# After each norm, the first projection job on TensorE takes its steps in turn with the norm's later transposes

## The chip, the cores and the metric

The kernel runs on one core of one Trainium2 chip, in float32 with matmuls on split operands. The metric is the device time of one execution in microseconds (us). Before the change the median of 3 runs is 2691.1 us (2689.13 to 2691.26).

## The reference

Two transformer blocks on x of 512 tokens by 1024 features, one after the other:

```python
# block 1 (dilated attention, conv FFN)
h = rms_norm(x, mixer_norm)                       # norm 0
x = x + dilated_attention_mixer(h, attn_w_in, ...)  # h @ w_in first
h = rms_norm(x, ffn_norm)                         # norm 1
x = x + conv_ffn(h, w_up, conv_w, conv_b, w_down)   # h @ w_up first
# block 2 (three attentions, gates, 16 experts)
h = rmsnorm(x, attn_norm_g)                       # norm 2
m = rmsnorm(mem, mem_norm_g)                      # norm 3, 256 rows
proj = h @ w_in;  mk, mv = split(m @ w_mem_kv)
x = x + merged(diff, window and memory attention) @ w_out
x = x + expert_choice_ffn(rmsnorm(x, ffn_norm_g), ...)   # norm 4
out = rmsnorm(x, final_norm_g)
```

Norms 0 to 3 are each followed by a projection that needs the normed rows with features on the partitions.

## The kernel before

**Engines and order.** Each engine has its own instruction stream, written by hand in program order; semaphores are all that orders them. There is no scheduler. TensorE (PE) does matmuls and transposes, ScalarE (ACT) and VectorE (DVE) read PSUM, GpSimd (POOL) prepares weights, SyncE (SP) loads them.

**Numbers as pairs.** A float32 matmul is done as three fp32r matmuls on a high and a low part: high weight by high activation, high by low, low by high (L1307, L1308, L1309). The low part is the value less the high part. POOL makes the pair of each half chunk of weights (`w_hi` at L457, `w_lo` at L460) into two buffers, half i waiting until half i-2 is used up (`halves[i-2]`). PE takes a half with `take` (waits on `w_split`), and one half is one *job* of 24 matmuls, 128 output features by all tokens: `to_features`, eight k-blocks of three matmuls.

**A norm.** ACT squares and sums each token tile (L592), takes the square root (L594); DVE takes the reciprocal and scales the tile into `xn` (L879, counted by `n_xn`). When all tiles are there, PE transposes the eight feature blocks kb = 0 to 7, four 128x128 transposes each (two for the memory), in `norm_T` (L1346), counted by `n_tp`. ACT then writes the high part of block kb out of PSUM (`h_hi`, L602, counted by `n_evA`), DVE the low part (`h_lo`, L885, counted by `n_evD`). Four PSUM banks serve the blocks in turn, so block kb from 4 on waits until block kb - 4 has been written out by DVE. After the last transpose `norm_ready` waits for all eight blocks:

```python
def norm_ready(k):
    pe.wait_ge(n_evD, 8 * (k + 1))
```

and only then does the first job begin. The blocks use banks 0 to 3, and the first job writes bank 0. The first jobs: queries of attention group 0 after norm 0, the first FFN block after norm 1, `proj_T(16, ...)` after norm 2, `proj_T(1, ...)` for the memory keys (256 tokens, `mem_hi`, `mem_lo`) after norm 3. At norm 0 PE also transposes the vectors of gains (L1341) into bank 7 ahead of block 4; DVE copies them to `vec`, which the write-out needs. Norm 4 (router) has code of its own.

Of the kernel before, what the change touches and what calls it, by code (L numbers as in the profile page):

```python
# [15 lines left out]
S, D, P = 512, 1024, 128  # L16
TT, KT = S // P, D // P
# [5 lines left out]
MEM = 256  # L23
# [22 lines left out]
def build(nc, I, out):  # L46
# [3 lines left out]
    with ctx:  # L50
# [88 lines left out]
        vrow = ar(0, 4, P)  # L139
# [424 lines left out]
        def _(act):  # L564
# [31 lines left out]
            def norm_hi(k, dst, gain, ntok):  # L596

                for kb in range(KT):
                    act.wait_ge(n_tp, 8 * k + kb + 1)
                    if kb == 0 and k:  # L600
                        act.wait_ge(n_evD, 8 * k)
                    A(dst[:, kb, :], ps[:, kb % 4, 0:ntok], F.Copy, scale=vec[:, gain + kb:gain + kb + 1]).then_inc(n_evA, 1)  # L602

            def norm_out(k, dst, gain, ntok):

# [254 lines left out]
        def _(dve):  # L860
# [3 lines left out]
            def link(ins):  # L864

                n_[0] += 1
                ins.then_inc(dve_c, 1)
                dve.wait_ge(dve_c, n_[0])
# [12 lines left out]
            def norm_lo(k, dst, high, gain, ntok):  # L881

                for kb in range(KT):
                    dve.wait_ge(n_evA, 8 * k + kb + 1)
                    V.scalar_tensor_tensor(out=dst[:, kb, :], in0=ps[:, kb % 4, 0:ntok],  # L885
                                           scalar=vec[:, gain + kb:gain + kb + 1], in1=high[:, kb, :].bitcast(f32),
                                           op0=ALU.mult, op1=ALU.subtract).then_inc(n_evD, 1)

# [6 lines left out]

            norm(0, x, xn)
            dve.wait_ge(vec_ps, 1)
            link(V.tensor_copy(vec[:], ps[:, 7, 0:NVEC]))
            V.tensor_scalar(vec[:, QG:QG + 3], vec[:, QG:QG + 3], DH ** -0.5, None, ALU.mult)
            V.tensor_scalar(vec[:, SUBG:SUBG + 1], vec[:, SUBG:SUBG + 1], 0.8, None, ALU.mult).then_inc(vec_done, 1)  # L900
            dve.wait_ge(vec_done, 1)
# [390 lines left out]
        def _(pe):  # L1292
# [38 lines left out]
            def tile_of(v, k, t):  # L1331
                return v[:, k, t * P:(t + 1) * P]

            def norm_T(k, src, ntile):

                pe.wait_ge(n_xn, nbase[k + 1])
                for kb in range(KT):
                    if k == 0 and kb == 4:
                        pe.wait_ge(in_vec, 16 * 13)
                        for i, (c0, n) in enumerate(((0, 84), (84, 88), (172, 44), (216, 7))):  # L1340
                            last = nc.tensor.transpose(ps[:, 7, c0:c0 + n], vrow[0:n, i, :], ident[0:n, 0:n])  # L1341
                        last.then_inc(vec_ps, 1)
                    if kb >= 4:
                        pe.wait_ge(n_evD, 8 * k + kb - 3)
                    for t in range(ntile):
                        last = nc.tensor.transpose(ps[:, kb % 4, t * P:(t + 1) * P], src[:, t, kb * P:(kb + 1) * P], ident[:])  # L1346
                    last.then_inc(n_tp, 1)

            def norm_ready(k):
                pe.wait_ge(n_evD, 8 * (k + 1))  # L1350

            pe.wait_ge(consts, 1)
            norm_T(0, xn, TT)
            norm_ready(0)

            for g in range(GROUPS):
                if g:
                    pe.wait_ge(o_ev, 8 * g)
                for b in range(9):  # L1360
                    n = 8 * g + b
                    if b < 8:
                        if n >= 4:
                            pe.wait_ge(qk_done, n - 3)
                        to_features(ps[:, n % 4, :], (h_hi, h_lo)).then_inc(qk_ps, 1)
                    if b:
                        m = n - 1
                        pe.wait_ge(sq_done, m + 1)
                        if m >= 2:
                            pe.wait_ge(rt_done, m - 1)  # L1370
                        mm(ps[:, 6 + m % 2, :], mean64[:], sq[:, m % 2, :], start=True, stop=True).then_inc(ssq_ps, 1)

                def v_banks(t):
                    if t == 2:
                        pe.wait_ge(rt_done, 8 * (g + 1))

                to_tokens([ps[:, 4 + t, :] for t in range(TT)], tile_of if g == 0 else lambda v, k, t: v[:, k, t::4],
                          (h_hi, h_lo), KT, v_ps, v_banks)
                pe.wait_ge(qk_done, 8 * (g + 1))
                pe.wait_ge(v_ev, TT * (g + 1))  # L1380
                for u in range(UB[g], UB[g + 1] + 2):
                    if u < UB[g + 1]:
                        _, h, tiles = units[u]
                        keys = k1_odd[:, h // 2, :] if h % 2 else qk[:, 4 + h // 2, :]
                        if u - 3 >= UB[g]:
                            pe.wait_ge(sm_done, u - 2)
                        for i, t in enumerate(tiles):
                            q = qk[:, h // 2, t * P:(t + 1) * P]
                            if g == 0:
                                for s in range(2):  # L1390
                                    kb = max(t - 1 + s, 0)
                                    last = mm(ps[:, 4 + u % 3, (2 * i + s) * P:(2 * i + s + 1) * P], q,
                                              keys[:, kb * P:(kb + 1) * P], start=True, stop=True)
                            else:
                                last = mm(ps[:, 4 + u % 3, i * P:(i + 1) * P], q,
                                          keys[:, t * P:(t + 1) * P], start=True, stop=True)
                        last.then_inc(s_ps, 1)
                    m = u - 2
                    if m >= UB[g]:
                        _, h, tiles = units[m]  # L1400
                        r = slice(64 * (h % 2), 64 * (h % 2) + 64)
                        pe.wait_ge(pt_done, m + 1)
                        if 8 * g + h >= 2:
                            pe.wait_ge(o_ev, 8 * g + h - 1)
                        for i, t in enumerate(tiles):
                            o = ps[r, 2 + h % 2, t * P:(t + 1) * P]
                            if g == 0:
                                for s in range(2):
                                    kb = max(t - 1 + s, 0)
                                    last = mm(o, v1[:, kb, h * DH:(h + 1) * DH], pt1[:, m % 2, (2 * i + s) * P:(2 * i + s + 1) * P],  # L1410
                                              start=(s == 0), stop=(s == 1))
                            else:
                                last = mm(o, v1[:, t, h * DH:(h + 1) * DH], pt1[:, m % 2, i * P:(i + 1) * P], start=True, stop=True)
                        last.then_inc(pv_done, 1)
                    m = u - 1
                    if UB[g] <= m < UB[g + 1]:
                        pe.wait_ge(p_done, m + 1)
                        if m - 2 >= 0:
                            pe.wait_ge(pt_done, m - 1)
                        for i in range(4):  # L1420
                            last = nc.tensor.transpose(ps[:, m % 2, i * P:(i + 1) * P], sm[:, m % 3, i * P:(i + 1) * P], ident[:])
                        last.then_inc(t_ps, 1)
# [20 lines left out]
            pe.wait_ge(x1_done, 8)  # L1443

            norm_T(1, xn, TT)
            norm_ready(1)
            for j in range(FB):
                if j >= 2:
                    pe.wait_ge(conv_done, 4 * (j - 1))  # L1450
                for i in range(2):
                    to_features(ps[:, 2 * (j % 2) + i, :], (h_hi, h_lo)).then_inc(f_ps, 1)
            pe.wait_ge(conv_done, 4 * FB)
            for f in range(FB):
                w = take(1)
# [15 lines left out]
            def proj_T(nblk, h, ntok):  # L1471
                for b in range(nblk):
                    n, first = jobs
                    jobs[0] += 1
                    pj_bank_free(pe, n, first)
                    to_features(ps[:, (n - first) % 4, 0:ntok], h, ntok).then_inc(pj_ps, 1)
# [22 lines left out]
                    last.then_inc(pj_ps, 1)  # L1499

            pe.wait_ge(x2_done, 8)
            norm_T(2, xn, TT)
            norm_ready(2)
            proj_T(16, (h_hi, h_lo), S)
            proj_tok((h_hi, h_lo), TT, D)
            proj_tok((h_hi, h_lo), TT, 256)
            pj_all_done(pe, J_F1)
# [91 lines left out]
            pe.wait_ge(wO_ev, WA_H // 2)  # L1599
            pe.wait_ge(wpt_done, 48)  # L1600
            pj_all_done(pe, J_M)
            norm_T(3, memn, MEM // P)
            norm_ready(3)
            jobs[:] = [J_M, J_M]
            for h in range(8):
                proj_T(1, (mem_hi, mem_lo), MEM)
                pe.wait_ge(on_sq, h + 1)
                if h >= 2:
                    pe.wait_ge(on_rt, h - 1)
                mm(ps[:, 4 + h % 2, :], mean128[:], osq[:, h % 2, :], start=True, stop=True).then_inc(on_ps, 1)  # L1610
# [186 lines left out]
```

## Time and profile before

| | |
|---|---|
| median of 3 runs | 2691.1 us |
| the profiled execution, its own time | 2690.93 us |
| its span in the profile | 2689.1 us |
| PE busy | 2372.0 us (88%) |
| POOL busy | 1024.7 us (38%) |
| DVE busy | 948.9 us (35%) |
| ACT busy | 497.4 us (18%) |
| mean granted clock of PE | 0.966 |

### The profile page before, as it was taken

The page shows a single profiled execution, that of the slowest core. Times are in us where ns is not written, and L with a number is a line of the kernel's source. Part 1 is how long each engine was busy: PE and PEld are TensorE (multiplying, and loading weights), DVE is VectorE, ACT ScalarE, POOL GpSimd, SP SyncE. Part 2 cuts the span into 40 slices and gives each one's busy share as a digit, 9 for nine tenths or more (in the row PEclk, how much of TensorE's full clock was granted, in tenths as well). Part 3 has the DMA queues.
Part 4 walks back from the last instruction along what each step waited for, and adds up shares of the span by engine and source line. Part 5 has one row for each costly group of instructions (what it writes and reads, how often), then busy time and mean ns, then how long its engine had stood idle before and what let it go on. Part 6 is the DMA issues. An engine that isn't in the chain of part 4 may idle for free.

```text
span 2689.1 us, 27043 instructions
## 1 busy us (share of the span) xinstructions
PE 2372.0 (88%) x11244; PEld 1567.0 (58%) x11244; DVE 948.9 (35%) x1323; ACT 497.4 (18%) x1067; POOL 1024.7 (38%) x497
## 2 busy tenths in 40 slices
PE   5999968999999998898899997699988888888886
PEld 4778837888777865576678886533323232332322
DVE  4664664565111056665613453302110101111012
ACT  2324232111001034575311101000000000000001
POOL 5444605888777753443458886000000000000000
PEclk9999979999999999999999999699999999999999
DMA  4111201332222210111312225399999999999997
GB/s 142 65 48 48 91 4 48 103 101 95 93 94 80 94 63 32 47 33 51 107 63 94 95 94 208 144 417 418 417 418 417 418 417 417 417 416 417 418 417 285
DMA packets 172342, 527.43 MB, mean 196 GB/s; under 512 B 9955, under 2 KB 92092, under 8 KB 139452
## 3 DMA queue, kind: packets, MB, share of 16 engines
q1 hardware_dynamic: 169008, 521.17, 50.0%
q10 hardware_dynamic: 3211, 4.51, 0.5%
q8 instruction: 90, 1.47, 0.2%
q14 instruction: 33, 0.26, 0.0%
HBM read 523.56 MB, written 2.10 MB: 195 GB/s over the span
## 4 chain that ended last, share of the span: by engine, by line
PE 71%; DMA 13%; DVE 11%; ACT 2%; issue 2%; ACTq 0%; POOL 0%; SPq 0%; DVEq 0%; POOLq 0%
PE ps L1307 9%; PE ps L1308 9%; PE ps L1309 9%; PE ps L1767 8%; PE ps L1740 7%; DMA hT<-in_w_exp_up 5%; PE ps L1460 5%; DMA arena<-in_w_exp_up 4%; DMA ring<-in_w_exp_up 4%; PE ps L1323 3%; PE ps L1325 3%; PE ps L1324 3%; PE ps L1701 2%; PE ps L1725 1%; PE ps L1516 1%
## 5 line engine op out<-in xcount | busy, mean ns | idle before, releaser
L457 POOL TENSOR_TENSOR w_hi<-ring,one 128x1024 fp32r<-128x1024 f32 x208 | 403.2, 1939 | 525.4 <-PE ps L1309 283.7
L460 POOL TENSOR_TENSOR w_lo<-ring,w_hi 128x1024 fp32r<-128x1024 f32 x222 | 543.9, 2450 | 58.0 <-ACT w_hi L778 41.6
L1307 PE MATMUL ps<-h_hi,w_hi 128*128 128x512 f32 x864 | 345.5, 400 | 8.5 <-DVE h_lo L885 5.9
L1309 PE MATMUL ps<-h_hi,w_lo 128*128 128x512 f32 x864 | 337.1, 390 | 0.0
L1308 PE MATMUL ps<-h_lo,w_hi 128*128 128x512 f32 x864 | 337.1, 390 | 0.0
L552 POOL TENSOR_TENSOR arena<-arena 128x512 f32<-128x512 f32 x8 | 8.4, 1047 | 837.3 <-PE ps L1713 797.4
L1740 PE MATMUL ps<-ring,arena 128*64 128x512 f32 x944 | 212.6, 595 | 42.4 <-DMA ring<-in_w_exp_up 41.6
L1740 PE MATMUL ps<-arena 128*64 128x512 f32 x848 | 191.8, 595 | 40.0 <-DMA arena<-in_w_exp_up 40.0
L1307 PEld LDWEIGHTS ps<-h_hi,w_hi 128*128 128x128 f32 x864 | 162.6, 188 | 50.2 <-DVE h_lo L885 6.7
L1308 PEld LDWEIGHTS ps<-h_lo,w_hi 128*128 128x128 f32 x864 | 162.7, 188 | 36.7 <-issue 4.3
L1309 PEld LDWEIGHTS ps<-h_hi,w_lo 128*128 128x128 f32 x864 | 162.6, 188 | 34.3
L1740 PEld LDWEIGHTS ps<-ring,arena 128*64 128x64 f32 x944 | 71.4, 137 | 180.4 <-issue 179.2
L1740 PEld LDWEIGHTS ps<-arena 128*64 128x64 f32 x848 | 64.4, 137 | 164.3 <-issue 164.1
L1243 DVE TENSOR_TENSOR arena<-ps,arena 64x1024 f32<-64x1024 f32 x32 | 39.2, 1226 | 307.1 <-ACT arena L839 306.4
L839 ACT ACTIVATE arena<-ps 64x1024 f32<-64x1024 f32 x32 | 30.8, 1009 | 571.5 <-PE ps L1740 571.5
L1252 DVE TENSOR_TENSOR x<-ps,x 128x512 f32<-128x512 f32 x64 | 42.9, 689 | 259.3 <-PE ps L1725 258.9
L1767 PE MATMUL ps<-arena 128*64 128x512 f32 x528 | 122.3, 610 | 11.7 <-DVE arena L1274 11.7
L913 DVE RECIPROCAL arena<-arena 128x512 f32<-128x512 f32 x24 | 80.5, 3352 | 66.9 <-ACT arena L629 66.8
L1014 DVE SCALAR_TENSOR_TENSOR arena<-ps,vec,arena 128x511 f32<-128x511 f32 (+1 forms) x88 | 59.9, 743 | 110.9 <-ACT arena L668 110.9
L1767 PE MATMUL ps<-ring,arena 128*64 128x512 f32 x416 | 92.2, 593 | 5.5 <-DVE arena L1274 5.5
L1281 DVE COPY arena<-ps 64x512 f32<-64x512 f32 x16 | 11.1, 694 | 224.4 <-PE ps L1767 224.4
L1767 PEld LDWEIGHTS ps<-arena 128*64 128x64 f32 x528 | 37.7, 141 | 86.6 <-issue 72.1
(297 smaller groups left out, 3876.8 us busy)
## 6 DMA issues: line engine op xcount, KB each, us to landing
arena<-in_w_exp_down SPq DMA_DIRECT2D x66, 1024.0 KB, 20.0
ring<-in_w_exp_gate SPq DMA_DIRECT2D x59, 1024.0 KB, 24.0
ring<-in_w_exp_up SPq DMA_DIRECT2D x59, 1024.0 KB, 25.4
arena<-in_w_exp_gate SPq DMA_DIRECT2D x53, 1024.0 KB, 21.9
arena<-in_w_exp_up SPq DMA_DIRECT2D x53, 1024.0 KB, 23.3
ring<-in_w_exp_down SPq DMA_DIRECT2D x52, 1024.0 KB, 22.0
ring<-in_w_in SPq DMA_DIRECT2D x34, 1024.0 KB, 5.1
ring<-in_ffn_w_up SPq DMA_DIRECT2D x22, 1024.0 KB, 5.0
```

What stands on the lines that cost most here:

```text
L457: nc.gpsimd.tensor_tensor(hi, w, one[:].unsqueeze(2).to_broadcast(list(w.shape)), ALU.mult).then_inc(w_high, 1)
L460: nc.gpsimd.tensor_tensor(lo, w, hi.bitcast(f32), ALU.subtract).then_inc(w_split, 1)
L913: V.reciprocal(rr[:, n % 2, :], rt[:, n % 2, :]).then_inc(rr_done, 1)
L1307: mm(o, w[0][:, k, :], h[0][:, k, 0:ntok], start=(k == 0), stop=False)
L1308: mm(o, w[0][:, k, :], h[1][:, k, 0:ntok], start=False, stop=False)
L1309: last = mm(o, w[1][:, k, :], h[0][:, k, 0:ntok], start=False, stop=(k == KT - 1))
L1323: mm(o, hi, w[0][:, k - k0, :], start=(k == 0), stop=False)
L1324: mm(o, hi, w[1][:, k - k0, :], start=False, stop=False)
L1325: last = mm(o, lo, w[0][:, k - k0, :], start=False, stop=(k == nk - 1))
L1460: last = mm(ps[:, 2 * t + half, :], tile_of(a_, f, t), w_[:, 0, half * 512:half * 512 + 512], start=(f == 0 and a_ is act_hi and w_ is w[0 ...
L1740: last = mm(ps[64 * i:64 * i + 64, c, :], xeT[:, k, a * CAP:(a + 1) * CAP], w[:, c * 512:c * 512 + 512], start=(k == 0), stop=(k == KT - 1))
L1767: last = mm(ps[64 * half:64 * half + 64, 4, :], act_e[:, f, :], w[:, j * D + half * 512:j * D + half * 512 + 512], start=(f == 0), stop=(f ...
```

## The change

`norm_T` and `norm_ready` go. `norm_into` does the norm's transposes and the first job in one loop of twelve passes. Passes 0 to 3 transpose blocks 0 to 3. Pass kb from 4 on waits for block kb - 4 to be written out, transposes block kb (while there is one), and does the three matmuls of k-block kb - 4. The job's weights are taken ahead of the first transpose. The blocks' PSUM banks move from 0 to 3 to banks 4 to 7 (ACT L602, DVE L885, PE), since the job's output is in bank 0 meanwhile; the gain vectors' bank moves from 7 to 3. No instruction with work in it is added or removed. The four callers:

```diff
-                    A(dst[:, kb, :], ps[:, kb % 4, 0:ntok], F.Copy, scale=...).then_inc(n_evA, 1)
+                    A(dst[:, kb, :], ps[:, 4 + kb % 4, 0:ntok], F.Copy, scale=...).then_inc(n_evA, 1)
...
-                    V.scalar_tensor_tensor(out=dst[:, kb, :], in0=ps[:, kb % 4, 0:ntok],
+                    V.scalar_tensor_tensor(out=dst[:, kb, :], in0=ps[:, 4 + kb % 4, 0:ntok],
...
-            link(V.tensor_copy(vec[:], ps[:, 7, 0:NVEC]))
+            link(V.tensor_copy(vec[:], ps[:, 3, 0:NVEC]))
...
-            def norm_T(k, src, ntile):
-
+            def norm_into(o, k, src, ntile, h):
+
+                ntok = ntile * P
                 pe.wait_ge(n_xn, nbase[k + 1])
-                for kb in range(KT):
+                w = take(KT)
+                for kb in range(KT + 4):
                     if k == 0 and kb == 4:
                         pe.wait_ge(in_vec, 16 * 13)
...
-                            last = nc.tensor.transpose(ps[:, 7, c0:c0 + n], vrow[0:n, i, :], ident[0:n, 0:n])
+                            last = nc.tensor.transpose(ps[:, 3, c0:c0 + n], vrow[0:n, i, :], ident[0:n, 0:n])
                         last.then_inc(vec_ps, 1)
                     if kb >= 4:
                         pe.wait_ge(n_evD, 8 * k + kb - 3)
-                    for t in range(ntile):
-                        last = nc.tensor.transpose(ps[:, kb % 4, t * P:(t + 1) * P], src[:, t, kb * P:(kb + 1) * P], ident[:])
-                    last.then_inc(n_tp, 1)
-
-            def norm_ready(k):
-                pe.wait_ge(n_evD, 8 * (k + 1))
+                    if kb < KT:
+                        for t in range(ntile):
+                            last = nc.tensor.transpose(ps[:, 4 + kb % 4, t * P:(t + 1) * P], src[:, t, kb * P:(kb + 1) * P], ident[:])
+                        last.then_inc(n_tp, 1)
+                    if kb >= 4:
+                        c = kb - 4
+                        mm(o, w[0][:, c, :], h[0][:, c, 0:ntok], start=(c == 0), stop=False)
+                        mm(o, w[0][:, c, :], h[1][:, c, 0:ntok], start=False, stop=False)
+                        last = mm(o, w[1][:, c, :], h[0][:, c, 0:ntok], start=False, stop=(c == KT - 1))
+                return last
...
-            norm_T(0, xn, TT)
-            norm_ready(0)
...
+                        if n == 0:
+                            norm_into(ps[:, 0, :], 0, xn, TT, (h_hi, h_lo)).then_inc(qk_ps, 1)
...
-            norm_T(1, xn, TT)
-            norm_ready(1)
...
+                    if (j, i) == (0, 0):
+                        norm_into(ps[:, 0, :], 1, xn, TT, (h_hi, h_lo)).then_inc(f_ps, 1)
...
-            norm_T(2, xn, TT)
-            norm_ready(2)
-            proj_T(16, (h_hi, h_lo), S)
+            norm_into(ps[:, 0, :], 2, xn, TT, (h_hi, h_lo)).then_inc(pj_ps, 1)
+            jobs[:] = [1, 0]
+            proj_T(15, (h_hi, h_lo), S)
...
-            norm_T(3, memn, MEM // P)
-            norm_ready(3)
             jobs[:] = [J_M, J_M]
             for h in range(8):
-                proj_T(1, (mem_hi, mem_lo), MEM)
+                if h:
+                    proj_T(1, (mem_hi, mem_lo), MEM)
+                else:
+                    norm_into(ps[:, 0, 0:MEM], 3, memn, MEM // P, (mem_hi, mem_lo)).then_inc(pj_ps, 1)
+                    jobs[0] += 1
```

## Rows read from the trace of the kernel before

**Rows 1.** Page, part 2: busy tenths of PE and GB/s moved, 40 slices of 67.2 us.

```profile
PE   5999968999999998898899997699988888888886
...
GB/s 142 65 48 48 91 4 48 103 101 95 93 94 80 94 63 32 47 33 51 107 63 94 95 94 208 144 417 418 417 418 417 418 417 417 417 416 417 418 417 285
```

**Rows 2.** Line L885 (h_lo, mem_lo on DVE): who waited for it, us and times (first of its rows).

```profile
  PE ps L1307: 6.9, 4
```

**Rows 3.** Timeline of norm 1: start us, us, engine, line, operation, count, idle before.

```profile
428.97 5.87 PE L1346 MATMUL ps<-ident,arena 128*128 128x128 f32 x32 [7.21 <-DVE arena L879]
...
430.81 6.11 DVE L885 SCALAR_TENSOR_TENSOR h_lo<-ps,vec,h_hi 128x512 fp32r<-128x512 f32 x8 [1.99 <-ACT h_hi L602]
...
436.98 0.50 PE L1307 MATMUL ps<-h_hi,w_hi 128*128 128x512 f32 x1 [2.14 <-DVE h_lo L885]
...
442.57 0.39 PE L1307 MATMUL ps<-h_hi,w_hi 128*128 128x512 f32 x1
```

**Rows 4.** PE by stretch: length us, busy (instructions), granted clock, DMA share, GB/s.

```profile
428.97:433.20 4.23, 4.23 (x20) 0.50 0.00 0
433.40:436.90 3.50, 1.44 (x13) 1.00 0.00 0
...
811.04:815.50 4.46, 4.46 (x21) 0.50 0.25 84
...
819.10:822.30 3.20, 3.20 (x8) 0.50 0.12 29
...
1255.40:1259.10 3.70, 3.70 (x17) 0.50 0.00 0
```

**Rows 5.** Timeline of norm 2.

```profile
814.88 4.88 POOL L505 TENSOR_SCALAR arena<-arena 128x896 f32<-128x896 f32 x2
...
819.08 0.79 PE L1307 MATMUL ps<-h_hi,w_hi 128*128 128x512 f32 x1 [2.15 <-DVE h_lo L885]
...
820.52 0.63 PE L1307 MATMUL ps<-h_hi,w_hi 128*128 128x512 f32 x1
...
821.80 0.63 PE L1307 MATMUL ps<-h_hi,w_hi 128*128 128x512 f32 x1
...
826.19 0.39 PE L1307 MATMUL ps<-h_hi,w_hi 128*128 128x512 f32 x1
```

**Rows 6.** Timeline of norm 0 and the split of job 0's weights.

```profile
14.90 2.67 POOL L460 TENSOR_TENSOR w_lo<-ring,w_hi 128x1024 fp32r<-128x1024 f32 x1
...
29.90 3.48 PE L1346 MATMUL ps<-ident,arena 128*128 128x128 f32 x16 [2.33 <-DVE h_lo L885]
...
34.94 0.50 PE L1307 MATMUL ps<-h_hi,w_hi 128*128 128x512 f32 x1 [1.56 <-DVE h_lo L885]
...
40.52 0.39 PE L1307 MATMUL ps<-h_hi,w_hi 128*128 128x512 f32 x1
```

**Rows 7.** PE by stretch at norm 0, same columns as in rows 4.

```profile
30.40:30.60 0.20, 0.20 (x3) 0.75 0.00 0
...
33.80:34.00 0.20, 0.00 (x0) 0.71 0.00 0
```

**Rows 8.** Timeline of norm 3.

```profile
1250.57 3.71 PE L1346 MATMUL ps<-ident,arena 128*128 128x128 f32 x16 [4.24 <-DVE arena L879]
...
1255.37 0.58 PE L1307 MATMUL ps<-mem_hi,w_hi 128*128 128x256 f32 x1 [1.08 <-DVE mem_lo L885]
...
1259.59 0.28 PE L1309 MATMUL ps<-mem_hi,w_lo 128*128 128x256 f32 x1
...
1260.07 1.02 PE L1610 MATMUL ps<-arena,mean 128*128 128x512 f32 x2
```

**Rows 9.** Timeline of PE where transposes and matmuls alternate in the window attention.

```profile
1233.08 0.48 PE L1495 MATMUL ps<-h_hi,w_hi 128*128 128x512 f32 x1
1233.39 0.39 PE L1496 MATMUL ps<-h_lo,w_hi 128*128 128x512 f32 x1
...
1237.40 1.03 PE L1560 MATMUL ps<-ident,arena 128*128 128x128 f32 x8
```

More of the change, by code:

```diff
@@ L601, in norm_hi @@
                         act.wait_ge(n_evD, 8 * k)
-                    A(dst[:, kb, :], ps[:, kb % 4, 0:ntok], F.Copy, scale=vec[:, gain + kb:gain + kb + 1]).then_inc(n_evA, 1)
+                    A(dst[:, kb, :], ps[:, 4 + kb % 4, 0:ntok], F.Copy, scale=vec[:, gain + kb:gain + kb + 1]).then_inc(n_evA, 1)
             def norm_out(k, dst, gain, ntok):
@@ L1364, in _ @@
                             pe.wait_ge(qk_done, n - 3)
-                        to_features(ps[:, n % 4, :], (h_hi, h_lo)).then_inc(qk_ps, 1)
+                        if n == 0:
+                            norm_into(ps[:, 0, :], 0, xn, TT, (h_hi, h_lo)).then_inc(qk_ps, 1)
+                        else:
+                            to_features(ps[:, n % 4, :], (h_hi, h_lo)).then_inc(qk_ps, 1)
                     if b:
@@ L1451, in _ @@
                 for i in range(2):
-                    to_features(ps[:, 2 * (j % 2) + i, :], (h_hi, h_lo)).then_inc(f_ps, 1)
+                    if (j, i) == (0, 0):
+                        norm_into(ps[:, 0, :], 1, xn, TT, (h_hi, h_lo)).then_inc(f_ps, 1)
+                    else:
+                        to_features(ps[:, 2 * (j % 2) + i, :], (h_hi, h_lo)).then_inc(f_ps, 1)
             pe.wait_ge(conv_done, 4 * FB)
@@ L1601, in _ @@
             pj_all_done(pe, J_M)
-            norm_T(3, memn, MEM // P)
-            norm_ready(3)
             jobs[:] = [J_M, J_M]
             for h in range(8):
-                proj_T(1, (mem_hi, mem_lo), MEM)
+                if h:
+                    proj_T(1, (mem_hi, mem_lo), MEM)
+                else:
+                    norm_into(ps[:, 0, 0:MEM], 3, memn, MEM // P, (mem_hi, mem_lo)).then_inc(pj_ps, 1)
+                    jobs[0] += 1
                 pe.wait_ge(on_sq, h + 1)
```

## Prediction, made before the changed kernel was run

> **What bounds the kernel now.** I read the page's slices first, then the waits for the line that fills `h_lo`, then a timeline of each of the four norms with the granted clock beside it. The reader is to see in the slices that PE is nearly full up to about 1680 us, and that from then on the weights of the experts come in at 417 GB/s, slice after slice [rows 1]. So the first 1680 us are set by PE and by the short chains on which it waits, and the last 1000 us by loads that begin when PE reaches them. An earlier end of one PE job before that point therefore moves everything behind it by as much, unless another engine's own work comes in between; I come back to that. The waits of PE's first matmul for `h_lo` are 6.9 us in all, one at each of the norms 0 to 3 [rows 2]. That is 0.26% of the time: what can be won by filling them alone.
>
> **Norm 1, to see the pattern.** The 32 transposes begin at 428.97 and cover 5.87 us, the write-out of the eight blocks on DVE begins at 430.81 and takes 6.11 us (0.76 a block), PE stands still for 2.14 us, the first job's matmuls begin at 436.98 and the second job's at 442.57 [rows 3]. The job thus takes 5.59 us, 0.33 for its first matmul and 0.229 for each later one. The clock is 0.50 up to about 433.3 and 1.00 from there [rows 4]: 20 transposes lie in the slow part, 0.21 us each (4.23 us for 20), and 12 behind it in about 1.56 us, 0.13 each.
>
> **The change, part by part.**
>
> *Work.* The same 32 transposes and 24 matmuls (16 and 24 at norm 3) on PE, the same eight ACT and eight DVE instructions. Other banks cost nothing that a row shows: the reads have the same shapes. No DMA moves, and PE passes no queue.
>
> *The earlier take of the weights.* It stands ahead of all transposes now, so a late half chunk would hold those too. The tightest case is norm 0: POOL ends the half at 14.90 + 2.67 = 17.57, and the transposes begin after 23 us. At norm 2 POOL is in its mask work until 814.88 + 4.88 = 819.76 [rows 5], but the half for job 0 was made before that, and the next half (for job 2) can start only when job 0 is done, after 822 in my sum. Cost nothing, with more than 2 us of cover.
>
> *Waits inside the loop.* Pass kb waits for block kb - 4, which the transpose of block kb had to wait for anyway. New waits are those of passes 8 to 11, for blocks 4 to 7. From the end of a block's transposes to the end of its `h_lo` norm 1 shows 1.74 us (block 0: transposes end about 429.82, `h_lo` begins 430.81 and takes 0.76) [rows 3]. Behind the last transposes PE has the matmuls of k-blocks 3 to 6 to do before it needs block 7: 12 x 0.229 = 2.75 us. So the write-out is hidden with 1.0 us to spare, more where the clock is low. Behind PE's loop the second job is queued; it waits for nothing new.
>
> *Switching.* Seven more changes between transposes and matmuls at each norm. A matmul behind a short instruction of another kind took 1233.39 - 1233.08 = 0.31 us instead of 0.23, and eight transposes in a row behind matmuls 1.03 us, the same 0.13 each [rows 9]. So each run of matmuls that follows transposes costs 0.1 us, four in place of one: 0.3 us a norm. Bounds: nothing (the load of the weights hides), and 0.6 if the transposes behind a matmul pay as well.
>
> *Norm 1.* All of the moved matmuls fall behind 433.3, where the clock is full: 20 transposes, which come first in both orders but for one block, fill the slow part. Gain: 2.14 - 0.3 = **1.8 us**.
>
> *Norm 2.* Same gap, 2.15 us. But here, after the gap, the clock was 0.50 again from 819.1 to 822.4 [rows 4], and three matmuls took 821.80 - 820.52 = 1.28, 0.427 each [rows 5]. Those 3.3 us at half speed did the work of 3.3 x 0.229 / 0.427 = 1.77, a loss of 1.5 us. PE had stood still in the stretch before that fall; at full clock it will now run through it, so I take the fall away with the gap: 2.15 + 1.5 - 0.3 = **3.4 us**. Bounds: 1.85 if the clock falls all the same, 3.7 with free switches.
>
> *Norm 0.* PE waits 1.56 us at 34.94 [rows 6]. The clock fell at about 30.5, after the pause that ends at 29.90 and which stays, and rose at about 33.9 [rows 7]. The slow part holds some 3.4 us of work in both orders; now it holds matmuls at 0.427 too. Of the gap, 0.5 us lie at half speed and are worth half. Stepping through: block 4 until 30.3, its three matmuls until 31.7, block 5 until 32.5, three matmuls until 33.85, block 6 until 34.4, three matmuls (0.79) until 35.2, block 7 until 35.7, three more until 36.5, four k-blocks of 0.69 until 39.25; before, it was 40.52 [rows 6]. Gain **1.2 us**.
>
> *Norm 3* (256 tokens). The 16 transposes begin at 1250.57 and the matmuls at 1255.37, the next instruction behind the job at 1260.07; the full clock comes at about 1259.2 [rows 8]. At low clock 17 matmuls took 3.70, about 0.213 each [rows 4], at full clock four steps 0.48, 0.12 each [rows 8]. Run without a pause from 1250.57, 16 transposes and 24 matmuls at low clock all through take 40 x 0.213 = 8.5 us, until 1259.1: gain 0.9. If the clock rises while they run, as it did at norms 1 and 2 some 4.3 to 4.5 us behind the start of the transposes, it would be at about 1255.1: 4.0 us of slow work are left and take 2.2, with 0.4 for the switches until 1257.7: gain 2.4. PE will be as unbroken there as it was at norms 1 and 2, so I take **2.1 us**.
>
> **Sum.** 1.2 + 1.8 + 3.4 + 2.1 = 8.5 us, from the profiled execution's own 2690.93 (span 2689.1 and 1.8 around it): 2682.4. The median of the runs is 0.2 above that execution, so **2682.5 us**.
>
> **A page that speaks against it.** The granted clock at norm 1 went from 0.50 to 1.00 at 433.3 when PE had done nothing but transposes since 428.97 [rows 4], so transposes count as work for the clock here. The Trainium skill, page "TensorE: Matmul & The Clock Gate", Part 4 (PE-mode transpose), says that the full rate does not engage for transposes. By that rule a stretch of transposes and matmuls by turns could stay at half rate; by the row it rises. What the former would make of the time is the last rival below.
>
> **The rivals.**
>
> *A: as above.* For it: every step is a row of the profile, and PE is the engine that works next. Chance 0.72. Its own range is 2679.5 to 2685.5.
>
> *B: only the gaps are won.* The clock falls and rises as before, or the median execution has no fall at norm 2: 1.2 + 1.8 + 1.85 + 0.9 = 5.75, so 2685.3; with dearer switches 4.6, so 2686.5. For it: the fall came at norm 2 and not at norm 1, after gaps of the same length, so it is a matter of chance between executions. Against: it may as well come at both. Chance 0.12, and half of it is within 0.2%.
>
> *C: the gain is taken back later.* DVE sets the pace in the memory's norm of heads behind 1265, and POOL in its weights; if these don't begin earlier when job 0 does, norm 3 gives nothing, and with norm 0 swallowed likewise 1.8 + 3.4 = 5.2 us remain: 2685.9; with norm 2 too, 2689. Against: what POOL, ACT and DVE do there is released by the end of jobs 0 and 1. Chance 0.11.
>
> *D: slower, by the clock.* If the mixed stretches stay at 0.50 until job 0 is done, 24 matmuls of 0.427 and all transposes of 0.213 take 17.1 us at norm 1 (446.0 against 442.57, +3.5), the same from 811.04 at norm 2 (828.1 against 826.19, +1.9), 12 transposes and 23.5 matmuls from 30.5 at norm 0 (43.1, +2.6), and -0.9 at norm 3: +7 us, 2698. Each microsecond that full clock comes later costs 1 - 0.229 / 0.427 = 0.46 us, so the gain of 8.5 is used up when it comes 18 us later in all, 4.6 us at each norm; that is where this case decides. Against: the rise after transposes alone. Chance 0.05.
>
> **How the numbers follow.** This measurement can tell about 0.2%, 5.4 us, from no change: below 2685.7 is faster. A and half of B give 0.78 to faster. The rest of B, C and the small gains of D give 0.18 to the same, and D in full 0.04 to slower. The range must leave out 2 in 10: at the low end A with a fall at norm 1 also avoided (1.5), free switches (1.2) and all of norm 3 (0.3 to 0.8), 12 us, 2679; at the high end B with its dearer switches, 2686.5. Beyond lie D and the worse part of C.
>
> **What would show it.** In the changed kernel's profile PE's first matmuls should start about 433.3 in norm 1's clock and its wait for `h_lo` should shrink from 6.9 us to nearly nothing at norms 1 to 3. The distance from the first transpose to the second job's first matmul should be 13.6 - 1.8 = 11.8 us at norm 1 and about 11.7 at norm 2 (15.15 before), 7.4 at norm 3 (9.5 before, to the next instruction), and 9.4 from the second set of transposes at norm 0 (10.62 before). The granted clock should be 1.00 without a break from its rise at norm 2 on. The distances between the norms should stay as they are: if they grow, C holds. I am wrong if PE waits in passes 8 to 11 for the write-out, if the matmuls behind a transpose take much more than 0.33 us, or if the clock stays at 0.50 through the mix.

## The result, and the profile after

The changed kernel takes 2675.93 us (median of 5 runs, 2675.6 to 2677.94) against 2689.13 for the kernel before in 5 runs (2687.18 to 2691.26). The ratio is 0.9956, with a 95% interval of 0.9945 to 0.9967: faster by 0.44%, some 13 us. The forecast was 2682.5 with a range of 2679.0 to 2686.5. The direction was right, and the time lies 3 us below the range. Three single executions in the measurements that follow, of 4832 us (the kernel before), 3119 us (warm_router) and 11302 us (warm_norms), are left out of every mean and median.

The page of the changed kernel, with the rows that answer to [rows 1]:

```profile
span 2676.1 us, 27040 instructions
...
PE   6999968999999988898899997699988888888886
...
GB/s 144 64 48 48 95 0 63 95 99 104 81 95 81 96 62 32 48 33 64 95 63 95 95 97 219 160 418 417 417 418 418 418 417 416 417 416 418 417 418 285
```

Little but the span has moved: the experts' loads run at the same 417 GB/s and only begin earlier. Line L885 in the changed kernel, who waited for `h_lo` and `mem_lo`, as in [rows 2]:

```profile
  PE ps L1349: 2.3, 1
```

The wait of the first matmul, 6.9 us in four, is gone. What is left is the pause of norm 0's second set of transposes (L1349), which the change does not touch. The timeline of PE and of DVE's last block at norm 1, against [rows 3]; L1353 to L1355 are the three matmuls of a k-block in the new loop, L1307 opens the second job:

```profile
426.05 4.50 PE L1349 MATMUL ps<-ident,arena 128*128 128x128 f32 x20 [7.16 <-issue]
...
431.12 0.60 PE L1349 MATMUL ps<-ident,arena 128*128 128x128 f32 x4
...
432.26 0.60 PE L1349 MATMUL ps<-ident,arena 128*128 128x128 f32 x4
...
434.75 0.75 DVE L885 SCALAR_TENSOR_TENSOR h_lo<-ps,vec,h_hi 128x512 fp32r<-128x512 f32 x1 [0.39 <-ACT h_hi L602]
...
436.58 0.39 PE L1353 MATMUL ps<-h_hi,w_hi 128*128 128x512 f32 x1
...
437.26 0.39 PE L1307 MATMUL ps<-h_hi,w_hi 128*128 128x512 f32 x1
```

From the first transpose to the second job are 11.21 us, where there were 13.60. The reader is to see two more things. The write-out of block 7 is done at 434.75 + 0.75 = 435.50 and needed at 436.58: 1.08 us to spare, as forecast. And a pass at full clock, from 431.12 to 432.26, takes 1.14 us; the forecast made it 4 x 0.13 + 0.1 + 3 x 0.229 = 1.31. PE by stretch in the changed kernel, columns as in [rows 4]: two stretches of norm 1, one of norm 2, two of norm 3:

```profile
426.05:430.20 4.15, 4.15 (x21) 0.50 0.00 0
430.40:437.20 6.80, 6.80 (x37) 0.99 0.00 0
809.30:816.00 6.70, 6.70 (x37) 0.99 0.05 13
1242.64:1246.20 3.56, 3.56 (x17) 0.50 0.02 5
1246.40:1249.00 2.60, 2.60 (x24) 1.00 0.00 0
```

At norm 2 the clock does not fall again after its rise; before, it fell behind the gap [rows 4]. At norm 3 it rises at about 1246.3, 3.7 us behind the first transpose, and 24 instructions then run at full rate. The stretches between the norms, which the forecast wanted unchanged, did change; they come with the further traces below.

### The profile page after: what moved, and what is told of

Its sections match the earlier page's. It is cut to its first block, busy times and chain, and to the rows that moved or that the text cites. A ratio compares the mean times of both kernels' runs of the same rounds, so it can differ in the third digit from the quotient of the medians.

```text
span 2676.1 us, 27040 instructions
## 1 busy us (share of the span) xinstructions
PE 2369.5 (89%) x11244; PEld 1564.5 (58%) x11244; DVE 945.3 (35%) x1323; ACT 498.2 (19%) x1067; POOL 1026.7 (38%) x497
## 4 chain that ended last, share of the span: by engine, by line
PE 72%; DMA 13%; DVE 10%; issue 2%; ACT 2%; ACTq 0%; POOL 0%; SPq 0%; DVEq 0%; POOLq 0%
PE ps L1307 9%; PE ps L1309 9%; PE ps L1308 9%; PE ps L1777 8%; PE ps L1750 7%; DMA hT<-in_w_exp_up 5%; PE ps L1468 5%; DMA arena<-in_w_exp_up 4%; DMA ring<-in_w_exp_up 4%; PE ps L1323 3%; PE ps L1325 3%; PE ps L1324 3%; PE ps L1711 2%; PE ps L1735 1%; PE ps L1524 1%
## 5 line engine op out<-in xcount | busy, mean ns | idle before, releaser
L1307 PE MATMUL ps<-h_hi,w_hi 128*128 128x512 f32 x840 | 334.9, 399 | 2.6 <-ACT arena L651 1.8
L1309 PE MATMUL ps<-h_hi,w_lo 128*128 128x512 f32 x840 | 327.2, 390 | 0.0
L1308 PE MATMUL ps<-h_lo,w_hi 128*128 128x512 f32 x840 | 327.0, 389 | 0.0
L1307 PEld LDWEIGHTS ps<-h_hi,w_hi 128*128 128x128 f32 x840 | 157.7, 188 | 42.6 <-issue 5.6
## 6 DMA issues: line engine op xcount, KB each, us to landing
arena<-in_w_exp_gate SPq DMA_DIRECT2D x53, 1024.0 KB, 21.6
```

The source lines that it names most:

```text
L1307: mm(o, w[0][:, k, :], h[0][:, k, 0:ntok], start=(k == 0), stop=False)
L1308: mm(o, w[0][:, k, :], h[1][:, k, 0:ntok], start=False, stop=False)
L1309: last = mm(o, w[1][:, k, :], h[0][:, k, 0:ntok], start=False, stop=(k == KT - 1))
```

## The experiments

All ratios are to runs of the kernel before beside them on the same chip. That kernel scatters: on five occasions its runs had means of 2689.4, 2688.7, 2686.8, 2687.1 and 2688.9 us, over all 76 runs 2688.0, single runs from 2681.8 to 2691.7. The changed kernel stays within 2675.6 to 2677.9 in 11 runs.

### One norm at a time

```diff
+            NEW = [2]                   # only2; [0], [1] and [3] in the others
-                    if kb >= 4:
+                    if kb >= 4 and k in NEW:
                         c = kb - 4
                         mm(o, w[0][:, c, :], h[0][:, c, 0:ntok], ...)
...
+                if k not in NEW:        # the old order: wait for all, then the job
+                    pe.wait_ge(n_evD, 8 * (k + 1))
+                    for c in range(KT):
+                        ...
```

The norms not in NEW also keep their old PSUM banks.

> Only norm 0 has the new order; norms 1 to 3 as before. By the two traces (first transpose of the second set to the second job: 10.62 before, 8.92 after) 1.7 us less than before; by the forecast's term 1.2. If the time between the norms also shrinks because of the change (388.45 to 386.99 us from norm 0's job to norm 1), about 3.

> Only norm 1 has the new order. By the traces (13.60 to 11.21) 2.4 us less; by the forecast's term 1.8.

> Only norm 2 has the new order. By the traces (15.15 to 11.26) 3.9 us less where the kernel before has the clock's fall behind the gap, and 2.4 where it has not; a mean between them over several executions. By the forecast's term 3.4.

> Only norm 3 (the memory) has the new order. By the traces (9.50 to 6.39) 3.1 us less; by the forecast's term 2.1. If the four gains of this call sum to about 11, the norms alone explain all but 2 us of the 13; if to about 8.5, half the surplus lies elsewhere or in chance; if to 13, none does.

| | ratio (95%) | us at its own norm in its trace |
|---|---|---|
| only0 | 0.9990 (0.9981 to 0.9999) | 9.56 |
| only1 | 0.9984 (0.9975 to 0.9993) | 10.94 |
| only2 | 0.9987 (0.9978 to 0.9995) | 11.18 |
| only3 | 0.9986 (0.9977 to 0.9994) | 7.06 |

Each norm gives something, and by the ratios the four sum to 0.53%, 14 us. But each interval is 2.4 us to either side, so this doesn't tell 11 from 13, and hardly 8.5. The column on the right says more: against the means of the kernel before in the table further down the four are 1.5, 2.6, 3.5 and 2.0 us less, 9.6 in sum. These are single traces set against means, and a norm's time also depends on where the clock is low, as the table shows; they bear out that each norm gives something, and no more than that.

### The order undone, the rest kept

```diff
+            NEW = []                    # old order at all four norms
+        BK = [4, 4, 4, 4]               # banks 4 to 7 stay, and so does the early take
```

> The old order (all transposes, then the wait for all blocks, then the job) with everything else of the change kept: the new PSUM banks and the early take of the weights. If the order alone matters, the time is that of the kernel before within 1 us. If the banks or the take give something, it is faster than before by that, up to the 4 us by which the change beat the forecast.

2688.73 us, ratio 1.0006 (0.9997 to 1.0015). Its norms take 10.64, 13.56, 15.12 and 7.73 us. The interval leaves room for a gain of 0.8 us or a cost of 4 us through the banks and the early take of the weights, and for nothing near the 11 us of the change: they are the order's.

### The clock kept up, the gap left

```diff
+                if k not in NEW:        # NEW = [], as in order_back
+                    pe.wait_ge(n_evD, 8 * k + 5)
+                    for i in range((5, 7, 7, 4)[k]):
+                        mm(ps[:, 3, 0:ntok], w[0][:, 0, :], h[0][:, 0, 0:ntok], start=True, stop=True)
                     pe.wait_ge(n_evD, 8 * (k + 1))
```

> The old order as in order_back, but in the gap ahead of the job PE does 5, 7, 7 and 4 matmuls (norms 0 to 3) whose result nobody reads, once five blocks are written out. The gap stays, only the clock is kept up. If the surplus of the change comes through the clock (no fall behind the gap, and falls elsewhere that go with it), this gives 2 to 5 us with no useful work moved; if it comes from filling the gaps alone, 0 to 1.5 us, from the fall at norm 2 that some executions have.

2687.75 us, ratio 0.9998 (0.9989 to 1.0007). The 2 to 5 us of a gain through the clock did not come, which fits the other half of the expectation; the whole run can't tell 1.5 us from none. Norm 2 in its trace:

```profile
806.85 5.79 PE L1358 MATMUL ps<-ident,arena 128*128 128x128 f32 x32 [8.04 <-issue]
812.64 1.89 PE L1341 MATMUL ps<-h_hi,w_hi 128*128 128x512 f32 x7
...
814.95 0.40 PE L1370 MATMUL ps<-h_lo,w_hi 128*128 128x512 f32 x1
815.19 0.40 PE L1371 MATMUL ps<-h_hi,w_lo 128*128 128x512 f32 x1
```

With seven matmuls for nobody (L1341) in the gap, the job's matmuls behind it run 0.24 us apart instead of the 0.427 of [rows 5], and the norm takes 13.36 us where order_back takes 15.12. But that the filling did it is not shown: with the old order and nothing in the gap, norm 2 took 13.35 in before_fourth and 13.60 in only1, also without a low clock behind the gap. What the traces do show is how often the fall comes. With the old order and an empty gap it is there in six of eight traces (before, before_again, before_third, order_back, only0, only3), with the new order in none of six (the three of the changed kernel, only2, pairs, warm_router). And they show its price. Norm 2 takes 15.1 us with gap and fall, 13.35 to 13.6 with the gap alone, and 11.2 with neither: 1.5 to 1.8 us for the fall and 2.1 to 2.4 for the gap. The forecast had 1.5 and 2.15.

### Fewer changes between transposes and matmuls

```diff
+                for kb in (4, 6):
+                    for i in range(2):
+                        pe.wait_ge(n_evD, 8 * k + kb + i - 3)
+                        blocks(kb + i)          # 4 transposes
+                    for i in range(2):
+                        last = step(kb + i - 4) # 3 matmuls
```

> The changed kernel with the alternation by two blocks: transposes of blocks 4 and 5, then k-blocks 0 and 1, and so on; half of the changes between transposes and matmuls. If each change costs 0.1 us as the forecast has it, 0.2 us less a norm, 0.8 in all than the changed kernel (minus what the later start of the first k-blocks costs); if the matmul behind a transpose only takes up what the transposes leave, the same time within 0.5 us.

2677.23 us, ratio 0.9964 (0.9951 to 0.9976), and 9.11, 11.13, 11.17 and 6.37 us at the norms: the changed kernel's own. In its trace at norm 1, eight transposes and six matmuls:

```profile
431.63 1.03 PE L1343 MATMUL ps<-ident,arena 128*128 128x128 f32 x8
...
433.89 0.40 PE L1347 MATMUL ps<-h_hi,w_hi 128*128 128x512 f32 x1
```

The eight transposes and the six matmuls behind them take 433.89 - 431.63 = 2.26 us, where two passes of the changed kernel take 2 x 1.14 = 2.28 for the same work with twice the changes. A change of kind costs nothing that these rows can show.

### More traces of both kernels

Copies of the two kernels without an edit.

> The changed kernel once more, beside more runs of the kernel before. The kernel before has been at means of 2689.4, 2688.7 and 2686.8 us on three occasions, the changed one at 2676.4. If the gain is the 11.1 us that the two traces show at the norms, about 2676.5 against 2687.6; if it is the 13 of the first measurement, 2 us more; if the 8.5 of the forecast, 3 us less.

> The kernel before once more, for a second trace of it. If the low clock behind the gap of norm 2 is there in every execution, the norm takes 15.1 us again from first transpose to second job; if it comes in some, 13.6. The stretches between the norms, which differ by up to 4 us between kernels that do the same work there, should differ from the first trace by as much.

> A third trace of the kernel before. If the shorter stretches belong to the change, from norm 0's job to norm 1 again 388.4 us and from norm 1's job to norm 2 368.45, as in both traces so far, against 387.0 and 367.5 in both of the changed kernel. If it is chance, one of the new traces shows the other kernel's numbers.

> A fourth trace of the kernel before, as for before_third. The kernels with norm 0 in the old order and another norm in the new one took 396.6 us for norm 0 and the stretch behind it together where the two traces of the kernel before have 399.0; if that is chance, about half of the new traces should have it, and it would explain the 10 us over which the kernel before scatters.

> A third trace of the changed kernel: the four norms 10.2 to 11.1 us shorter in sum than in the kernel before, as in the two so far, and 387.0 and 367.5 us between them if those belong to the change.

after_again: 2676.45 us beside a mean of 2687.1 for the kernel before, ratio 0.9958 (0.9945 to 0.9972). The single times are 2688.35, 2688.43 and 2687.23 for the kernel before and 2677.49 for the changed one. Each trace cut into stretches, us; a norm's column runs from its first transpose (norm 0: the first behind the pause) to the next job's first instruction:

| | to norm 0 | norm 0 | between | norm 1 | between | norm 2 | between | norm 3 | rest | span |
|---|---|---|---|---|---|---|---|---|---|---|
| before | 29.90 | 10.61 | 388.45 | 13.60 | 368.47 | 15.15 | 424.39 | 9.49 | 1429.07 | 2689.1 |
| before_again | 29.18 | 10.63 | 388.35 | 13.45 | 368.44 | 15.12 | 424.42 | 9.45 | 1427.52 | 2686.5 |
| before_third | 29.21 | 10.63 | 388.35 | 13.49 | 368.45 | 15.11 | 424.38 | 9.49 | 1427.51 | 2686.6 |
| before_fourth | 29.75 | 12.47 | 388.17 | 13.50 | 366.15 | 13.35 | 426.71 | 7.75 | 1427.57 | 2685.4 |
| after | 30.14 | 8.92 | 386.99 | 11.21 | 367.56 | 11.26 | 426.57 | 6.38 | 1427.12 | 2676.1 |
| after_again | 28.39 | 9.79 | 387.03 | 11.18 | 367.47 | 11.31 | 426.85 | 6.29 | 1426.99 | 2675.3 |
| after_third | 30.08 | 8.92 | 386.86 | 11.09 | 367.66 | 11.16 | 426.52 | 6.37 | 1427.04 | 2675.7 |

Means of four and of three: the norms together 48.3 and 38.0, 10.4 us less (1.9, 2.35, 3.45 and 2.7 for norms 0 to 3); everything else together 2638.6 and 2637.7, 0.9 less; the span 2686.9 and 2675.7, 11.2 less. The first trace of the kernel before, on which the forecast stands, is the longest of the four. The norms' columns are not independent of the stretches beside them, because the clock is low in different places. Three of these places bear on the result.

*Norm 2.* In before_fourth the job behind the gap is not slow:

```profile
817.78 0.50 PE L1307 MATMUL ps<-h_hi,w_hi 128*128 128x512 f32 x1 [1.97 <-DVE h_lo L885]
```

and PE by stretch there, columns as before:

```profile
816.00:821.00 5.00, 3.22 (x14) 1.00 0.11 26
```

The same gap, with the clock at 1.00 behind it. The slow matmuls come at norm 0's first job instead, which makes 12.47 of 10.6: they start 0.43 us apart up to about 38.2. (The steps say so; the view of the granted clock has 1.00 there.)

*The stretch from norm 2 to norm 3, and norm 3.* The stretch is about 2.2 us longer in the four of the seven traces whose norm 2 has no low clock, before or after the change. The forecast said that rival C holds if these distances grow; the rows show something else. The last 30 instructions of the window attention ahead of norm 3 take 2.81 us in the first trace of the kernel before (1242.7 to 1246.3, granted clock 1.00) and 4.89 in that of the changed kernel (1232.9 to 1238.3, granted clock 0.50). In the traces of the kernel before in which the clock is full there, it is low in norm 3 itself, which then takes 9.5 us instead of 7.75. So 1.7 us of norm 3's column only change their place. With the old order norm 3 takes 7.75 us in that state (before_fourth, only2, order_back) and with the new 6.35: the order gives 1.4 there. Norm 3 and the stretch ahead of it together take 434.0 us before and 433.0 after, 1.0 less.

*Norm 0 and the stretch behind it.* The stretch took 388.2 to 388.5 us in all four traces before and 386.9 to 387.0 in all three after, which looks like a gain of the change. In the first trace of either kernel the difference is one place more at which the clock is low:

```profile
231.95:235.25 3.30, 3.30 (x17) 0.50 0.92 312
```

in the kernel before, and the same place in the changed kernel:

```profile
230.30:233.90 3.60, 3.60 (x32) 1.00 0.92 291
```

The kernels with the old norm 0 do not agree about it: only1, only2 and only3 have 384.7 us in the stretch and 11.8 to 12.2 in the norm. Norm 0 and the stretch together take 396.5 to 400.6 us in eight traces of the old order (398.3 in the mean; fill, with its matmuls in the gap, is not among them) and 395.8 to 396.8 in six of the new (396.1), 2.2 less. The 396.6 us that the expectation looked for came in neither new trace of the kernel before.

### A faster version: no low clock at the start of a norm

What is left at a norm is its first 20 transposes at 0.50 (4.15 us for 21 instructions above). These kernels give PE something to do while it waits for the norm.

```diff
+                w = take(KT)            # ahead of the wait for the norm now
+                if k == 0:
+                    pe.wait_ge(n_xn, 1)
+                    spin(36)            # transposes of ident into bank 2
+                else:
+                    for i in range((0, 26, 30, 16)[k]):
+                        mm(ps[:, 2, 0:ntok], w[0][:, 0, :], h_hi[:, 0, 0:ntok], start=True, stop=True)
                 pe.wait_ge(n_xn, nbase[k + 1])
-                w = take(KT)
...
                         last.then_inc(vec_ps, 1)
+                        spin(14)
...
             pe.wait_ge(x3_done, 4)
+            spin(60)                    # ahead of the router's norm
...
+            spin(140)                   # while DVE ranks the tokens
             pe.wait_ge(slot_d, 1)
```

warm_norms has the first two parts, warm_router the last two, warm_all all, warm_more all with 76 and 150 for 60 and 140.

> The changed kernel, with matmuls and transposes whose result nobody reads where PE waits for a norm: 26, 30 and 16 matmuls ahead of norms 1 to 3, 36 transposes of the identity ahead of norm 0 and 14 in its pause, 60 ahead of the router's norm and 140 while the tokens are ranked. If the low clock at the start of each norm is the largest thing left there (20 transposes of 0.21 against 0.11 us), 2 us less at each of norms 1 to 3, 1 at norm 0, and 5 to 10 at the router and the first gathering, whose 64 matmuls take 9.4 us at 0.50: 12 to 18 us less than the changed kernel. If the other engines set the pace there, under 5.

> warm_all without the additions at the router: only the matmuls and transposes ahead of norms 0 to 3. By the trace of warm_all 4 to 6 us less than the changed kernel.

> Only the 60 and 140 transposes of the identity at the router. By the trace of warm_all 6 to 7 us less than the changed kernel; with warm_norms it should make up the 12 of warm_all.

> warm_all with 76 and 150 transposes of the identity at the router in place of 60 and 140. If the fall of the clock ahead of norm 4 cost warm_all what it lost against the sum of its parts, 3 to 5 us less than warm_all (2661 us); if the loss comes in the other stretches (5 us less gained by norm 1 than in warm_norms), the same as warm_all.

| | us, median | ratio to the kernel before (95%) |
|---|---|---|
| warm_norms | 2667.9 | 0.9927 (0.9914 to 0.9941) |
| warm_router | 2667.1 | 0.9924 (0.9910 to 0.9937) |
| warm_all | 2664.79 | 0.9916 (0.9902 to 0.9929) |
| warm_more | 2664.56 | 0.9909 (0.9895 to 0.9922) |

Beside the changed kernel's 2676.45, warm_norms gains 8.5 us and warm_router 9.4, both more than expected; together they give 12, the low end of what was expected, and not 18. warm_more is no faster than warm_all, and its runs range from 2659.6 to 2666.5. Its trace (span 2657.8) shows at the router, columns as before:

```profile
1657.20:1661.90 4.70, 4.67 (x42) 1.00 1.01 424
1662.30:1672.00 9.70, 9.70 (x49) 0.50 0.17 67
```

and warm_router, in the same run of transposes and 16-column matmuls:

```profile
1668.70:1676.60 7.90, 7.90 (x72) 1.00 0.86 354
```

In warm_more the clock fell while PE stood in an unbroken run of transposes and 16-column matmuls, and longer spins ahead did not prevent that. In warm_router it held through these 7.9 us, behind the same pause of 1.9 us that warm_all has ahead of its router norm and warm_more has filled. So the theory that this pause cost warm_all its loss falls. In the changed kernel the whole stretch ran at half rate, and the first 18 of the 64 matmuls of the first gathering:

```profile
1670.70:1690.00 19.30, 19.30 (x94) 0.50 0.35 145
1713.00:1716.90 3.90, 3.86 (x18) 0.50 0.02 4
```

The expectation had all 64 at half rate. They took 9.4 us and take 7.4 in warm_router; most of the router's gain is in its norm, 21.6 us from the first transpose (1670.70) to the one behind the 16-column matmuls (1692.29) before, 12.3 in warm_router.

Where the two parts lose against their sum can be read in the traces. From the end of norm 3's job to the end of the program warm_router takes 1415.3 us and warm_all 1421.1, with the clock at 0.50 from about 1668.6 on in warm_all's router norm. Between norms 0 and 1 warm_norms takes 384.6 us and warm_all, with the same instructions up to there, 388.6, at a granted clock of 0.97 and 0.95. Why the clock falls there in one execution and not in another stays open.

## Why the prediction was right in direction and too small

**What bounds the kernel, and the mechanism: right.** The wait for `h_lo` ahead of the first job vanished, the job's end moved by the gap, and the rest of the program followed: 10.4 us at the norms in the mean of the traces, 11.2 in the span. The rival in which the gain is taken back later failed: its sign, longer stretches between the norms, came between norms 2 and 3 (2.2 us), but 1.7 of that is norm 3's own slow time in another place, and the kernel before shows the same in one of its four traces. Some 0.5 us are left of it. The rival with the clock held down failed altogether: the mix ran at 0.99 from 430.4 on, 4.3 us after the first transpose. In the kernel before it rose at 433.3 behind transposes alone [rows 4]. The Trainium skill, page "TensorE: Matmul & The Clock Gate", Part 4 (PE-mode transpose), says that the full rate does not engage for transposes. This case's traces do not agree.

**Free steps: right.** Banks and the early take gave nothing (order_back), and the write-out stayed hidden with 1.1 us to spare.

**The base: wrong by 3 us.** The sum was hung on 2691.1, the median of three runs, and on a trace that turned out the longest of four. Over 76 runs the kernel before takes 2688.0. The range had no term for that, though a scatter of 2 us stood in the three runs. This alone puts 2682.5 at 2679.4.

**"Switching", and with it the passes: mis-sized.** The forecast took 0.13 us for a transpose from a run of twelve at full clock and added 0.1 for each set of matmuls behind transposes, 0.3 a norm. Both numbers count one thing twice: the run of transposes is modelled to its end, while the next matmul starts under it. A pass took 1.14 us against 1.31. At norm 1 three such passes lie at full clock, 0.5 us, and the norm gained 2.35 for 1.8. pairs, with half the changes, took the same time.

**Norm 0: mis-sized.** 1.2 forecast, 1.7 from first trace to first trace, 2.2 over all traces together with the stretch behind. The forecast had the clock fall 0.6 us behind the second set's first transpose, as before; it was at 1.00 from 30.15 to 31.1 in the changed kernel and at 0.50 only from there. So the first transposes and matmuls took 31.46 - 30.14 = 1.32 us where the forecast stepped through 1.8. No run shows that the new order moved this fall; as far as is known this part is luck.

**Norm 2: right.** 3.4 forecast, 3.45 in the mean of the traces, 3.9 where the kernel before has the fall and 2.1 to 2.4 where it has not. The size is partly luck: the forecast took the fall for one that is there each time, and it is there in six of eight.

**Norm 3: right by its column only.** 2.1 forecast, 2.7 in the mean, 3.1 trace against trace. But 1.7 of the 3.1 come from where the clock is low and are lost again ahead of the norm. The order gives 1.4 in that state, and 2.4 in the other (only3, 7.06 against 9.5), where the forecast's bounds were 0.9 and 2.4. Net of the stretch ahead, norm 3 gave 1.0: the term was too large by 1.1, since the forecast left out that the low clock ahead of norm 3 can lie in the window attention as well.

Of the 6.6 us between forecast and result, 3.1 are the base, 1.9 the norms' columns (10.4 against 8.5), 0.9 the stretches between them, and 0.7 that this measurement's median lies under the changed kernel's mean of 2676.6 over 11 runs. With each stretch counted to its norm the 11.2 us of the spans are 3.2 (norm 0 and behind it), 2.7 (norm 1 and behind it), 3.4 (norm 2), 1.0 (norm 3 and ahead of it) and 0.9 (the rest), against 1.2, 1.8, 3.4, 2.1 and nothing. Of the 0.9 of the rest, 0.4 come from the first trace alone, whose rest is 1.5 above the other three's, so no cause is claimed for it.

## What to carry to other kernels

Where an engine waits for all of a staged result and could use it in pieces, as PE did for `h_lo`, alternate producing and using, and price the gap that is filled and the low clock that followed it, each by itself. Take the base from as many runs as there are, and put its scatter into the range: here it was as large as most single terms. Look at a norm together with the stretches beside it: a low clock that goes from one place can come at the next. An operation's cost inside an alternating sequence is read from start to start over the whole pattern, not from the covered time of one kind plus a lengthening of the next.

## What the runs showed of the hardware that was not expected

The same program falls to half clock in different places in different executions: norm 2 with its job took 15.1 us in three traces and 13.35 in the fourth, norm 0 10.6 and 12.5. The kernel before scatters over 10 us in 76 runs, the changed one over 2.3 in 11. That the filled gaps narrow it is likely by these numbers, but which of them does is not shown.

PE at 1.2 GHz through a stretch in which the profile has it busy without a break (1670.7 to 1690.0) is no contradiction: a busy share says nothing of the clock. Keeping PE at work on results that nobody reads was worth 8.5 us at the norms and 9.4 at the router, each by itself, and 12 together.
